# Zero products ahead of the first norm, one ones-product fewer per norm, a reordered odd-mixer norm, scores first, and output in four pieces

### What is the reference?

```python
def rmsnorm(x, g):
    xf = x.astype(jnp.float32)
    y = xf * lax.rsqrt(jnp.mean(xf * xf, axis=-1, keepdims=True) + EPS)
    return (y * g.astype(jnp.float32)).astype(x.dtype)

# first block, i = 0 (even mixer) and i = 1 (odd mixer)
x = x + mixer(rmsnorm(x, norm_mix[i]), ...)
x = x + conv_ffn(rmsnorm(x, norm_ffn[i]), ...)

# second block, l = 0, 1
h = rms_norm(x, ln1_g[l]) * (1.0 + sc1) + sh1
z = h @ w_in[l]
...
s = (q_nope @ k_nope + q_rope @ k_rope) * scale        # 8 heads, 2 query tiles
o = softmax(where(mask, s, neg)) @ v
...
x = x + g1 * (merged @ w_out[l])
h2 = rms_norm(x, ln2_g[l]) * (1.0 + sc2) + sh2
x = x + g2 * (jnp.square(jax.nn.relu(h2 @ w_ff1[l])) @ w_ff2[l])
...
return rms_norm(x, final_g)
```

### Which lines change?

- TensorE runs seven fp32 products of zeros (`att[:, 0:2]`, cleared first by GpSimd) before anything else.
- Norm 0: the four pair sums are no longer added further; TensorE sums them with four ones-products. VectorE makes two of the four scaled pairs `xg` and GpSimd the other two. The small constants are loaded by ScalarE's queue.
- Norms 1, 2 and 4 to 8: VectorE adds block 6's square to `h[0]` between the two half updates of `x`, so that two ones-products remain of three.
- Norm 3 (after the odd mixer): blocks 4 and 5 are no longer added and have ones-products of their own (five in all); GpSimd makes all four `xg` pairs; the low part of a chunk is subtracted in two halves (`low_half`), each behind another chunk's update.
- MLA: TensorE's scores of a step are issued right after its gate chunk, ahead of the earlier heads' value products and transposes (`mla_q` is the old TensorE stage `mla_s`, renamed).
- `XG` uses `rb` for two of its pairs, not parts of `h`; the last norm's order is 0, 1, 2, 3, and each pair of blocks leaves on its own transfer.

```diff
@@ -35,6 +35,7 @@
 AX = mybir.AxisListType
 RAW, SPLIT, RELU = 3, 3, 3
 BUSY = 10
+WARM = 7
 EARLY, TOP_WORDS = 28, 22448
 CHUNK = 2048
 NEG = -1e30
@@ -356,7 +357,7 @@
         raw_in = [sem(f"raw_in{i}") for i in range(RAW)]
...
             unit_squares unit_sums unit_rstd unit_normed
             ar_copied la_done la_biased la_log la_diff gate_exps va_ready gla_q gla_k ket_done
             ket_copied att_done att_zero att_masked kv_done state_ready gla_o_done vb_ready silu_ag gate_ready
@@ -389,6 +390,19 @@
         first_out = h[:, 0:2, :]
         BEHIND_NORM = ("bq0", "up0v0", "od001", "up1g0", "cq0a", "fa0_0", "cq1a", "fa1_0")
 
+        def xg_landed(i, p):
+
+            if i == 0 and p >= 2:
+                return S["xg_pool"], p - 1
+            if i == 3:
+                return S["xg_pool"], 2 + p + 1
+            before = 0 if i == 0 else 4 * i - 2 if i < 3 else 4 * i - 6
+            return S["xg_ready"], before + p + 1
+
+        def joined(i):
+
+            return i if i < 3 else i - 1
+
         def gain_and_shift(i):
 
             if i == 8:
@@ -430,16 +444,23 @@
 
             pair = behind = 0
             for n, name in enumerate(names):
-                held = name in ("odo1", "odo2", "down0_3_1")
-                c(name, split=not held)
+                held = name in ("down0_3_1",)
+                if i == 3 and n:
+                    c(name, split=False)
+                    if n < 3:
+                        st_("high", name)
+                else:
+                    c(name, split=not held)
                 if pair > behind:
                     st_("sumsq", (i, behind))
                     behind += 1
                 if BY[name]["last"]:
                     st_("square", (i, pair)), st_("square_add", (i, pair))
-                    if pair < 3 or i in (1, 2):
+                    if i == 3 or pair < 3 or i in (1, 2):
                         st_("xg", (i, pair))
                     pair += 1
+                if i == 3 and n >= 2:
+                    st_("low_half", ("odo1", n - 2))
                 if held:
                     st_("high", name)
                 if after is not None:
@@ -448,15 +469,13 @@
                 st_("sumsq", (i, 3))
             if i == 2:
                 st_("low", "down0_3_1")
-            if i == 3:
-                st_("low", "odo1")
-
-        st_("trig")
+
         for p in range(4):
             st_("square", (0, p)), st_("square_add", (0, p))
         for p in range(4):
             st_("xg", (0, p))
-        st_("sumsq", (0, 2)), st_("sumsq", (0, 3))
+        st_("trig")
+        st_("sumsq", (0, 3))
         st_("first_split"), st_("norm", 0)
         c("bq0"), c("ar"), st_("ar")
         c("bk0", split=False), st_("la"), st_("unit", 0), high_low("bk0")
@@ -569,6 +588,7 @@
             for n in range(8):
                 name = f"gz{l}{'ab'[n // 4]}{n % 4}"
                 c(name, split=False)
+                each("mla_q", *pair[n])
                 if n >= 2:
                     each("mla_p", *pair[n - 2])
                 if n >= 1:
@@ -612,7 +632,7 @@
             elif stage == "norm" and i:
                 BEFORE_NORM[i] = done
 
-        XG = (sq[0], sq[1], h[:, 4:6, :], h[:, 2:4, :])
+        XG = (sq[0], sq[1], rb[0], rb[1])
         NORM_AFTER = {CH[n]["name"]: i for i, n in BEFORE_NORM.items()}
 
         def bank_of(ch, i=0):
@@ -689,8 +709,6 @@
             sp.dma_start(x[:, 0:4, :], xT[:, 0:4, :]).then_inc(S["x_in0"], 16)
             sp.dma_start(x[:, 4:8, :], xT[:, 4:8, :]).then_inc(S["x_in1"], 16)
             early = {k: where[LATE[k]][1] for k in LATE}
-            sp.dma_start(consts[:, 0:129], consts_d[:, 0:129]).then_inc(S["ones_in"], 16)
-            sp.dma_start(params[:, 0:32], params_d[:, 0:32]).then_inc(S["gains_in"], 16)
             for ch in CH:
                 n, w = ch["n"], ch["width"]
                 if n == RAW:
@@ -711,9 +729,10 @@
                     continue
                 sp.dma_start(raw[n % RAW][:, 0:w], stream[ch["at"] * P:(ch["at"] + w) * P]
                              .rearrange("(p w) -> p w", p=P)).then_inc(raw_in[n % RAW], 16)
-            sp.wait_ge(S["normed"], 36)
-            sp.dma_start(out, h[:]).then_inc(S["stored"], 16)
-            sp.wait_ge(S["stored"], 16)
+            for p in range(4):
+                sp.wait_ge(S["normed"], 32 + p + 1)
+                sp.dma_start(out[:, 2 * p:2 * p + 2, :], h[:, 2 * p:2 * p + 2, :]).then_inc(S["stored"], 16)
+            sp.wait_ge(S["stored"], 64)
 
 
         @block.tensor
@@ -876,23 +895,38 @@
             def sumsq(a):
 
                 i, p = a
-                if p < 2:
+                if p < 3:
                     return
-                if p == 2:
-                    claim(NB)
-                    if i == 0:
-                        pe.wait_ge(S["ones_in"], 16)
-                    pe.wait_ge(S["squares_added"], i + 1)
-                    pe.matmul(ps[NB][:, 0, :], col("ones"), h[:, 0, :], start=True, stop=False)
-                    return
-                if i:
+                claim(NB)
+                total = ps[NB][:, 0, :]
+                if i == 0:
+                    pe.wait_ge(S["ones_in"], 16)
+                    for pair in range(4):
+                        pe.wait_ge(S["squares_paired"], pair + 1)
+                        mm = pe.matmul(total, col("ones"), h[:, 2 * pair, :], start=pair == 0, stop=pair == 3)
+                    mm.then_inc(S["sumsq_ready"], 1)
+                elif i == 3:
+                    pe.wait_ge(S["squares_added"], i)
+                    pe.matmul(total, col("ones"), h[:, 0, :], start=True, stop=False)
+                    pe.wait_ge(S["squares_ready"], 4 * i + 3)
+                    pe.matmul(total, col("ones"), h[:, 4, :], start=False, stop=False)
+                    pe.matmul(total, col("ones"), h[:, 5, :], start=False, stop=False)
                     pe.wait_ge(S["square_half"], i)
+                    pe.matmul(total, col("ones"), h[:, 6, :], start=False, stop=False)
+                    pe.wait_ge(S["squares_ready"], 4 * i + 4)
+                    pe.matmul(total, col("ones"), h[:, 7, :], start=False, stop=True).then_inc(S["sumsq_ready"], 1)
                 else:
-                    pe.wait_ge(S["squares_ready"], 4)
-                pe.matmul(ps[NB][:, 0, :], col("ones"), h[:, 6, :], start=False, stop=False)
-                pe.wait_ge(S["squares_ready"], 4 * i + 4)
-                pe.matmul(ps[NB][:, 0, :], col("ones"), h[:, 7, :], start=False, stop=True).then_inc(S["sumsq_ready"], 1)
+                    pe.wait_ge(S["squares_joined"], joined(i))
+                    pe.matmul(total, col("ones"), h[:, 0, :], start=True, stop=False)
+                    pe.wait_ge(S["squares_ready"], 4 * i + 4)
+                    pe.matmul(total, col("ones"), h[:, 7, :], start=False, stop=True).then_inc(S["sumsq_ready"], 1)
                 free_after[NB] = (S["rstd_ready"], i + 1)
+
+            def warm_up():
+                zeros = att[:, 0:2].rearrange("p a b c -> p (a b c)")
+                pe.wait_ge(S["warm_ready"], 1)
+                for _ in range(WARM):
+                    pe.matmul(ps[TB][:, 0, :], zeros[:, 0:P], zeros[:, 0:TOK], start=True, stop=True)
 
             def late(_):
                 pe.wait_ge(S["late_in"], 32)
@@ -1094,7 +1128,7 @@
                           start=True, stop=True).then_inc(S["qrot_done"], 1)
                 free_after[TB] = (S["qs_ready"], l + 1)
 
-            def mla_s(a):
+            def mla_q(a):
                 l, u = a
                 hh, qt = u // 2, u % 2
                 U = 16 * l + u
@@ -1145,7 +1179,8 @@
...
                           gla_kv=gla_kv, diff_p=diff_p, dil_p=dil_p, dil_p2=dil_p2, mla_p=mla_p,
                           gla_o=gla_o, diff_s=diff_s, diff_t=diff_t, dil_s=dil_s, dil_t=dil_t,
-                          krot=krot, wide=wide, qrot=qrot, mla_s=mla_s, mla_t=mla_t)
+                          krot=krot, wide=wide, qrot=qrot, mla_q=mla_q, mla_t=mla_t)
+            warm_up()
             for stage, i in order:
                 if stage in stages:
                     stages[stage](i)
@@ -1291,13 +1326,11 @@
 
             def xg(a):
                 i, p = a
-                if i == 0 or p == 3:
+                if i in (0, 3) or p == 3:
                     return
                 if i < 3:
                     high_of_gain(i, 2 * p)
                     high_of_gain(i, 2 * p + 1).then_inc(S["gain_high"], 1)
-                if p == 2:
-                    act.wait_ge(S["squares_added"], i + 1)
                 times_gain(i, 2 * p)
                 times_gain(i, 2 * p + 1).then_inc(S["xg_ready"], 1)
 
@@ -1310,10 +1343,12 @@
                     act.activation(h[:, 6, :], x[:, 6, :], ACT.Square).then_inc(S["square_half"], 1)
                     if i < 3:
                         high_of_gain(i, 6)
-                    else:
+                    elif i > 3:
                         times_gain(i, 6)
```

(72 more changed lines are left out.)

### What did one profiled run look like?

The page is one execution under the profiler, slowest core; times in us unless marked ns, Lnnn a source line. Parts: engine busy times, 40 slices in busy tenths (PEclk is TensorE's granted clock), DMA queues, the critical chain, the costliest instruction groups (busy, mean ns, idle before and its releaser), DMA issues.

```text
span 1350.2 us, 25612 instructions
## 1 busy us (share of the span) xinstructions
PE 1311.3 (97%) x10914; PEld 1271.5 (94%) x10914; DVE 988.6 (73%) x1232; ACT 744.8 (55%) x968; POOL 322.7 (24%) x165
## 2 busy tenths in 40 slices
PE   7999999999999999999999999999999999999997
PEld 6889999999899999999999999999999999999997
DVE  5975799976677489998658776999865877644443
ACT  5647666555665466655555656454445565555432
POOL 5000055600000015640033002763002400266200
PEclk9999999999999999999999999999999999999999
DMA  8333677775655457776344446899934444455550
GB/s 299 129 126 118 258 265 271 267 273 188 219 186 173 141 188 280 281 271 237 141 171 154 176 164 224 299 316 348 369 105 177 161 163 179 160 188 187 187 188 32
DMA packets 40865, 278.72 MB, mean 206 GB/s; under 512 B 4656, under 2 KB 5168, under 8 KB 9264
## 3 DMA queue, kind: packets, MB, share of 16 engines
q1 hardware_dynamic: 33696, 226.23, 47.1%
q10 hardware_dynamic: 7056, 50.86, 10.2%
HBM read 276.02 MB, written 1.05 MB: 205 GB/s over the span
## 4 chain that ended last, share of the span: by engine, by line
PE 77%; DVE 14%; ACT 4%; issue 3%; DMA 0%; POOL 0%; SPq 0%; DVEq 0%; ACTq 0%; POOLq 0%
PE bank L864 20%; PE bank L866 20%; PE bank L865 20%; DVE low L1586 6%; DVE adax L1954 2%; PE bank L830 2%; ACT high L1174 2%; PE bank L823 2%; PE bank L824 2%; PE bank L842 1%; PE bank L844 1%; PE bank L843 1%; PE bank L907 1%; PE bank L1139 1%; PE bank L1110 1%
## 5 line engine op out<-in xcount | busy, mean ns | idle before, releaser
L1586 DVE TENSOR_TENSOR low<-raw,high 128x2048 fp32r<-128x2048 f32 (+3 forms) x223 | 497.2, 2233 | 198.7 <-ACT high L1174 198.1
L864 PE MATMUL bank<-op_high,low 128*128 128x256 f32 (+1 forms) x1896 | 533.8, 282 | 6.1 <-DVE low L1586 5.4
L865 PE MATMUL bank<-op_low,high 128*128 128x256 f32 (+1 forms) x1896 | 526.1, 277 | 0.0
L866 PE MATMUL bank<-op_high,high 128*128 128x256 f32 (+1 forms) x1896 | 526.1, 277 | 0.0
L1174 ACT ACTIVATE high<-raw 128x2048 fp32r<-128x2048 f32 (+3 forms) x223 | 406.9, 1826 | 127.8 <-PE bank L866 112.3
L864 PEld LDWEIGHTS bank<-op_high,low 128*128 128x128 f32 (+1 forms) x1896 | 354.2, 187 | 12.6 <-DVE low L1586 8.3
L865 PEld LDWEIGHTS bank<-op_low,high 128*128 128x128 f32 (+1 forms) x1896 | 355.4, 187 | 2.6 <-issue 1.9
L866 PEld LDWEIGHTS bank<-op_high,high 128*128 128x128 f32 (+1 forms) x1896 | 354.3, 187 | 0.3
L864 PE MATMUL bank<-act_high,low 128*128 128x256 f32 x864 | 240.5, 278 | 1.1 <-DVE low L1586 1.1
L866 PE MATMUL bank<-act_high,high 128*128 128x256 f32 x864 | 239.6, 277 | 0.0
L865 PE MATMUL bank<-act_low,high 128*128 128x256 f32 x864 | 239.5, 277 | 0.0
(11 more groups left out here) (325 smaller groups left out, 1825.2 us busy)
## 6 DMA issues: line engine op xcount, KB each, us to landing
raw<-stream SPq DMA_DIRECT2D x197, 1024.0 KB, 5.0
adaw<-ada ACTq DMA_DIRECT2D x28, 1024.0 KB, 6.5
adax<-ada ACTq DMA_DIRECT2D x20, 1024.0 KB, 6.1
raw<-stream SPq DMA_DIRECT2D x10, 768.0 KB, 5.0
raw<-stream SPq DMA_DIRECT2D x10, 512.0 KB, 3.6
raw<-stream SPq DMA_DIRECT2D x2, 640.0 KB, 3.9
x<-xT SPq DMA_DIRECT2D x2, 512.0 KB, 4.4
out<-h SPq DMA_DIRECT2D x1, 1024.0 KB, 3.9
```

The source lines that it names most:

```text
L864: pe.matmul(o, wl[:, w], oh[:, k, :], start=one, stop=False, skip_group_check=True)
L865: pe.matmul(o, wh[:, w], ol[:, k, :], start=False, stop=False, skip_group_check=True)
L866: mm = pe.matmul(o, wh[:, w], oh[:, k, :], start=False, stop=end, skip_group_check=True)
L1586: dve.tensor_tensor(low[m % SPLIT][:, at:w], raw[m % RAW][:, at:w], high[m % SPLIT][:, at:w], ALU.subtract).then_inc(S["low_ready"], 1)
```

### What were the times without the change?

| | |
|---|---|
| time, median of 3 (lowest to highest) | 1358.62 us (1349.72 to 1359.92) |
| profiled execution | span 1350.2 us; no other time of it is given |
| TensorE (PE) busy | 1311.3 us, 97% |
| VectorE (DVE) busy | 988.6 us, 73% |
| ScalarE (ACT) busy | 744.8 us, 55% |
| GpSimd (POOL) busy | 322.7 us, 24% |
| HBM traffic | 276.02 MB read, 205 GB/s over the span |
| chain that ended last | PE 77%, DVE 14%, ACT 4%, issue 3% |

### What did the forecast say?

The prediction took TensorE, busy for 97% of the span, as the bound; its terms of 3, 2, 2, 0.7 and 1.5 us summed to about 9 us (0.7%), giving 1349.5 us, from 1340 to 1355.

### Did it help?

New time over old: 0.9954, so close to no change.

The changed kernel took 1348.63 us in the median of 20 runs (1336.69 to 1359.15), the kernel before 1354.96 us (1346.26 to 1367.06): ratio 0.9954, 95% interval 0.9933 to 0.9975. It is faster by about 6.3 us, 0.46%. In a second comparison the ratio was 0.993 (0.9901 to 0.9959), with medians 7.6 us apart (1348.51 and 1356.08 us); a ratio here is taken over the runs and is not the quotient of two medians. The profiled execution of the changed kernel took 1342.07 us; its span is 1340.3 us, against 1350.2 us in the profile before.

A forecast was written before the change was run, and what follows sets the result against it.

The forecast's parts named there:

- the sum's terms: Start 3 us, odd mixer's norm 2 us, seven other norms net 2 us, scores first 0.7 us, output in pieces 1.5 us.
- the norm after the odd mixer: Norm 3: TensorE's 2.29 us wait and two records at 1.10 us instead of 0.67 shrink; counted 2 us.
- the start: Up to norm 0: zero products and earlier weights give 3 us, 1.5 from the rate and 1.5 from an earlier first norm.
- The attention order: Scores first in the attention: 100 us hold 2.15 us of TensorE idleness; counted 0.7 us for both layers.
- One ones-product less per norm: Seven other norms: one ones-product goes, worth 0.4 us where TensorE was busy, for an added VectorE add; net 2 us.
- a delay off for one place: Six-block chunk near 660 us: the added VectorE add delays the second half update by about 0.2 us.
- The output in pieces: End of the kernel: the last quarter leaves at the same time but is a quarter as large; counted 1.5 us.

### Why was the prediction right, and where its terms were off?

The prediction said faster by about 9 us (1349.5 us, most likely within 1% of before). The kernel took 1348.63 us, 6.3 us less than the kernel before, and in a second comparison 0.7% less. Direction and size held, with some luck: the time of 1349.5 us was counted down from 1358.62 us, the median of three runs, while the kernel before took 1354.96 us in the comparison; and of the sum's terms three were too large and two too small, so that the errors balanced.

**The main cause: a block squared too late in one norm, and weight products that come closer together in the attention.** Cut at the nine norms, most stages repeat within 0.7 us between executions of one kernel. By those stages the largest gains are the norm after the odd mixer (3.0 us) and the two attention stages (2.6 us); the start adds 1.7 us and the end 1.1 us. In the norm after the odd mixer, ScalarE squared the freshly updated block only after two scalings and the rounding of a 1 MB weight chunk, so that TensorE stood 2.29 us and then got 1.2 GHz (granted clock 0.50 of full) for the next products. With the scalings on GpSimd and the chunk rounded ahead, five ones-products (the products that sum the squares) run back to back and the stage is 3.0 to 3.1 us shorter in every trace that has the new order; with this norm alone put back it is 146.45 us again, against 143.31. The prediction named this wait and the slow product behind it. Its own two rows add up to 2.7 us (2.29, and 1.10 instead of 0.67), of which it counted 2; with the last product, which took 1.06 us instead of 0.70, they add up to the 3.1 us measured.

**The attention order was the step that was mis-sized most.** The change issues the attention scores of a step ahead of the earlier heads' value products and transposes. The prediction took TensorE's idle time in the attention, 2.15 us in 100, as the most that this could give back, and wrote down 0.7 us for two layers. Between two kernels that differ only in the scores' place and the store, the two attention stages differed by 3.2 us (156.35 and 156.26 us against 154.78 and 154.58). Little of it is idle time: in windows of 60 us at the same place TensorE's idle time differed by 0.4 us, and 480 products stood against 493. It is the spacing of busy products. In the older order (value products, transposes, scores) the weight products of about a third of the stage come every 118 ns and the others every 113; with scores first nearly all come every 113 ns. The timeline of the kernel before, then of the changed one, at the same group of the attention:

```profile
742.10 0.55 PE L1121 MATMUL bank<-consts,MS 128*128 128x128 f32 x3
742.48 0.82 PE L1110 MATMUL bank<-MK,MQ 96*128 96x128 f32 x4
742.95 0.47 PE L864 MATMUL bank<-smallq_high,low 128*128 128x256 f32 x1
743.25 0.28 PE L865 MATMUL bank<-smallq_low,high 128*128 128x256 f32 x1
...
744.43 0.28 PE L866 MATMUL bank<-smallq_high,high 128*128 128x256 f32 x1
```

```profile
737.15 0.82 PE L1144 MATMUL bank<-MK,MQ 96*128 96x128 f32 x4
737.90 0.87 PE L1173 MATMUL bank<-MT,mv 128*64 128x128 f32 x6
738.70 0.55 PE L1155 MATMUL bank<-consts,MS 128*128 128x128 f32 x3
739.25 0.36 PE L883 MATMUL bank<-smallq_high,low 128*128 128x256 f32 x1
739.45 0.28 PE L884 MATMUL bank<-smallq_low,high 128*128 128x256 f32 x1
...
740.59 0.28 PE L885 MATMUL bank<-smallq_high,high 128*128 128x256 f32 x1
```

From the second to the last of these weight products, ten steps, it is 1.18 us in the kernel before (743.25 to 744.43) and 1.14 us in the changed one (739.45 to 740.59); the busy column reads 0.28 us for every product of both, so that only the starts tell it. Taking the weight products that follow each other without a pause in groups of nine, 38 to 41 of 107 groups were over 116 ns a step in the six stages in the old order, and 3 to 16 in the twelve with scores first; 35 groups at 5 ns a product are 1.6 us, an estimate that agrees with the stages. Why the order sets the spacing was not found; that the order is the cause is shown by the two kernels that differ in it, and every attention stage of nine executions agrees, the six in the old order at 156.3 to 156.8 us and the twelve with scores first at 154.6 to 155.7.

**One ones-product less per norm: the right sign, the wrong norms.** In seven norms VectorE adds one more block's squares, which saves TensorE one of three products. The prediction gave 0.4 us for each of seven norms and took a delay off for one place, where the last chunk has six blocks. That place, norm 3 to 4, gains 0.1 us at the same product rate (185.59 to 185.49 us). The traces show 0.5 us gained from norm 1 to 2 (182.46 to 181.98 us), and 0.7 us lost in each of the two norms behind the attention: with three products and no added add those stages took 154.7 us, with it 155.4. There VectorE gets to the first half's update late, behind a 2.29 us weight subtraction, so that the second half's result already waits, and square and add stand between the two updates. In the same norms the scaled pairs no longer lie in the buffer of squares, so ScalarE doesn't wait for VectorE's sums before it squares block 6: the square starts 0.51 us after the update does, where it was 0.93. That gave back 0.4 us each (156.75 to 156.3 us in a kernel that keeps this move, with the start and the odd norm) and was in no term of the sum. So the 2.6 us of the two attention stages are 0.8 from this move and 3.2 from the scores' place, less 1.4 for the added add. Of the other five norms, the last stage also shows a gain at the same product rate, 0.7 us (179.25 to 178.58, with the buffer's move in it). If all five gain 0.5 us, an estimate, the part is worth 1 us, where 2 us were forecast.

**The start: 3 us forecast, 1.7 us to norm 0.** The sum of norm 0 is read at 9.1 us instead of 10.6 to 10.9. The prediction laid 1.5 us to an earlier first norm, which is what came, and 1.5 us to the product rate, through seven zero products ahead of it. The rate is worth that much where it is late: of three executions with the old start, two had a product only every 0.21 us until 16.5 us and read the sums of the next small norm at 32.7 us, and the third, at full rate from 11.66 us, at 31.31 us. But it is not shown that the zero products bring it. Without them, in the one execution taken, norm 0 was read 0.2 to 0.5 us later and the next small norm at 30.78 us, with them at 30.54 to 30.77 us, because four ones-products that start at 6 us had TensorE at its full rate by the time the weights arrived. And in two of five executions with the zeros the clock fell to half soon after the first weight products, and the small norm was read at 31.4 us. Counted there, the start gains 1.9 to 2.2 us against a late rate and 0.5 to 0.8 us against an early one, without the fallen clock. The earlier first norm has three likely parts that were not taken apart: the sum by four products without VectorE's chain of adds, the weights issued 0.9 us sooner, and two scaled pairs on GpSimd.

**The output in pieces: 1.5 us forecast, 0.9 us measured.** From the last write to the end it is 3.4 us instead of 4.3, and with one store but the other changes to the last norm in place, norm 8 to the end took 7.75 us instead of 7.97, which is 0.2 us more of gain. The Trainium skill, "DMA: Bandwidth & Descriptors", section "Anatomy of one DMA — SWDGE (gpsimd) path", says of another path that each transfer has a fixed part of about 2 us beside one that grows with its size. The profile of this kernel's path agrees in kind: a store of 256 KB took 2.8 us to land and one of 1024 KB 3.9 us, so that a quarter of the bytes is far from a quarter of the time.

**What was given back.** Both traces of the full change have a stretch of 3.4 us at half the granted clock near 111 us, which lengthens the first stage by 1.7 to 2.0 us (137.13 and 136.81 us, against 135.14 without it). Whether the change makes it more likely is open: the kernel before had one there in its second trace and not in its first. Taken over the stages without the last three feed-forward ones, whose length goes by the product rate, the full change gains 1.7 us to norm 0, 0.5 us from norm 1 to 2, 3.0 us to norm 3, 2.6 us in the two attention stages and 1.1 us at the end, 8.9 us; the stage from norm 0 to 1 gives back 0.9 us. That leaves 8 us, within the interval of either comparison (0.9933 to 0.9975 of before is 3.4 to 9.1 us, 0.9901 to 0.9959 is 5.6 to 13.4 us). The joined squares, the attention order and the output alone measured 0.9957 of before, and the start with the odd norm alone 0.9961, so neither half carries the result by itself. The two halves add up to 11 us, more than the whole measured; their intervals, 3 to 4 us to either side, are wide enough for that.

### What carries over to other kernels?

When TensorE waits for a small step of another engine, look at what lies ahead of that step in that engine's queue: taking one 1.9 us rounding and two scalings out of the way of a square, with the rest of that norm's reordering, was worth 3.1 us. Busy time isn't a floor; count the products in equal windows, since a stream at 118 ns a product instead of 113 shows in no busy or clock column. And cut the execution at events that repeat before comparing two spans: here single feed-forward stages of one and the same kernel differed by 6 us, as much as the whole change.

### What did the runs show of the hardware?

- TensorE's stream of fp32r products with 256 columns has two rates at the same granted clock of 1.00, and stays in one for long: for nearly all of a feed-forward stage, or for about half of it, as in norm 5 to 6 of four executions. Windows of the same 160 us of the kernel before, of the changed kernel, and of the changed kernel with only its start and odd norm:

```profile
1165.00:1325.00 160.00, 160.00 (x1359) 159.95 (x1358) 71.30 (x40) 74.64 (x71) 62.79 (x32) 1.00 0.52 178
```

```profile
1165.00:1325.00 160.00, 160.00 (x1415) 160.00 (x1414) 71.56 (x41) 73.70 (x69) 61.67 (x32) 1.00 0.52 178
```

```profile
1165.00:1325.00 160.00, 160.00 (x1360) 159.95 (x1360) 70.89 (x40) 73.14 (x68) 60.66 (x32) 1.00 0.52 178
```

  160 us over 1359 is 118 ns and over 1415 is 113 ns. It costs up to 7 us a stage and falls on other stages in the next execution of the same kernel. Four such stages could make much of the spread of 20 us between runs of one kernel, an estimate from these stages. What puts the stream into one or the other at the start of such a stage stays open.
- Of the granted clock, all stretches showed one of two levels. The Trainium skill, "TensorE: Matmul & The Clock Gate", section "What's actually happening", names the same two, 1.2 and 2.4 GHz; the windows agree, with 0.50 over a stretch that lies wholly inside and 1.00 elsewhere. The half level came right behind the 2.3 us wait of the odd norm in all four executions that had this wait, and there in none of the five without it. It also came near 111 to 114 us in five of nine executions, one of them of the kernel before. At the very start the column says nothing: it reads 1.00 from 12 to 15 us in the kernel before, where products come every 0.21 us.
- With the zero products running, a stretch at half clock still began at 11.3 and 12.1 us in two of five executions, behind a 2.2 us wait for the first weights; a third had the same wait and kept its clock. A window inside one of them, in the kernel with the start and odd norm alone:

```profile
11.40:14.70 3.30, 3.30 (x18) 3.30 (x17) 3.30 (x6) 2.78 (x5) 0.07 (x1) 0.50 1.04 385
```

  18 products in 3.3 us, so that the zeros, which ended at 6.2 us there, and the ones-products behind them did not hold the rate until the work came.
